# Hybrid SSD and attention encoder layer on eight cores: new order of the last minima, the k copy and the first state product in the near steps

## The diff under test

Four things in the near steps, and a renaming. (1) VectorE takes the minima of the last pair of the convolution phase at the start of slot 0, ahead of k's copy, where they stood behind it. (2) k's copy from PSUM is split: VectorE copies rows 0 to 63, and then ScalarE, after VectorE's half, rows 64 to 127; ScalarE does this between the exponentials of the first and the second pair of the convolution phase. (3) The copy of the last q unit goes from ScalarE to VectorE. (4) On TensorE the first state product of tile u = 1 moves from the end of slot 2 to slot 3, behind that slot's scores and ahead of its projection; the second one stays behind slot 3's projection. Five semaphores of the dt chain become one.

```diff
--- before.py
+++ after.py
@@ -210,10 +210,11 @@
     s_pf = [sem("pj_free%d" % b) for b in range(2)]
     s_cf2 = [sem("conv_free%d" % b) for b in range(4)]
     s_dtf, s_cvb, s_bw = sem("dt_free"), sem("conv_bias"), sem("bw")
+    s_kh = sem("k_first_half")
     s_halo, s_xst = sem("halo"), sem("xbc_store")
 
-    s_u, s_e, s_l, s_dt, s_a, s_ahi, s_r, s_alo, s_dtc = (
-        sem("u"), sem("e"), sem("l"), sem("dt"), sem("a"), sem("ahi"), sem("r"), sem("alo"), sem("dtc"))
+    s_u, s_e, s_l, s_asp, s_alo, s_dtc = (
+        sem("u"), sem("e"), sem("l"), sem("a_split"), sem("alo"), sem("dtc"))
     s_cs, s_cc, s_dd, s_ex, s_cex, s_ln, s_dtd, s_bi = (
         sem("cs"), sem("cc"), sem("dd"), sem("ex"), sem("cex"), sem("ln"), sem("dtd"), sem("bi"))
     s_wp, s_wT, s_cst = sem("W_parts"), sem("W_transposed"), sem("cs_store")
@@ -821,15 +822,18 @@
             for s in range(nslots(t)):
                 for q in qslot(t, s):
                     pe_qk(q)
+                for cc, s0 in owned(t):
+                    if s - s0 == 3:
+                        pe_st(cc, 1, 0)
                 if s in pu:
                     pe_unit(t, pu[s])
                 for cc, s0 in owned(t):
-                    if 1 <= s - s0 <= 6:
-                        u = 1 if s - s0 <= 3 else 0
-                        if s - s0 in (1, 4):
-                            pe_xT(cc, u)
-                        else:
-                            pe_st(cc, u, (s - s0 - 2) % 3)
+                    if s - s0 in (1, 4):
+                        pe_xT(cc, 1 if s - s0 == 1 else 0)
+                    if s - s0 == 3:
+                        pe_st(cc, 1, 1)
+                    if s - s0 in (5, 6):
+                        pe_st(cc, 0, s - s0 - 5)
                 if c == NF - 1:
                     if s in (1, 3):
                         pe_xTf(c, 1 if s == 1 else 0)
@@ -908,6 +912,16 @@
         ac.wait_ge(s_qk, max(0, min(2 * NP, 16 * (2 * (t - NF) - 2))))
         ac.activation(QT[t % 2][:, :, 2 * b:2 * b + 2, :], bank(t, n)[:].rearrange("p (a u s) -> p u a s", a=2, u=2),
                       AF.Copy, scale=0.125).then_inc(freesem(t, n), 1)
+
+    def ac_k(t):
+
+        s0 = tile_of(t, 0) % 6
+        ac.wait_ge(*done(t, "k"))
+        ac.wait_ge(s_xz, 3)
+        ac.wait_ge(s_qk, max(0, min(2 * NP, 16 * (2 * (t - NF) - 3))))
+        ac.wait_ge(s_kh, t - (NF - 1) + 1)
+        ac.activation(KTz[64:128, 1, :, s0 * 128:s0 * 128 + 256],
+                      bank(t, "k")[64:128].rearrange("p (a b) -> p a b", a=2), AF.Copy).then_inc(freesem(t, "k"), 1)
 
     def ac_silu(c, b):
         n = "c%d" % b
@@ -997,13 +1011,17 @@
             for s in range(nslots(t) + 1):
                 for H in esslot(t, s):
                     ac_es(H)
-                for q in pslot(t, s):
+                for q in pslot(t, s)[:1]:
+                    ac_p(q)
+                if s in pu and pu[s] == "k":
+                    ac_k(t)
+                for q in pslot(t, s)[1:]:
                     ac_p(q)
                 if t == NS and 17 <= s <= 20:
                     ac_z(0, s - 17)
                 if s in pu and pu[s] in ("x4", "x1", "x3"):
                     ac_xp(t, int(pu[s][1]))
-                if s in pu and pu[s] in ("q1", "q3"):
+                if s in pu and pu[s] == "q1":
                     ac_q(t, int(pu[s][1]))
                 if t < NS:
                     if s == 4:
@@ -1080,11 +1098,8 @@
         dv.wait_ge(*done(t, "k"))
         dv.wait_ge(s_xz, 3)
         dv.wait_ge(s_qk, max(0, min(2 * NP, 16 * (2 * (t - NF) - 3))))
-        for par in range(2):
-            r = slice(par * 64, par * 64 + 64)
-            m = dv.tensor_copy(KTz[r, par, :, s0 * 128:s0 * 128 + 256],
-                               bank(t, "k")[r].rearrange("p (a b) -> p a b", a=2))
-        m.then_inc(freesem(t, "k"), 1)
+        dv.tensor_copy(KTz[0:64, 0, :, s0 * 128:s0 * 128 + 256],
+                       bank(t, "k")[0:64].rearrange("p (a b) -> p a b", a=2)).then_inc(s_kh, 1)
 
     def dv_v(t, u):
         n = "v%d" % u
@@ -1114,18 +1129,18 @@
         if own(t):
             dv.wait_ge(s_bi, t - NF)
         dv.scalar_tensor_tensor(out=dtv[:], in0=tsm[:], scalar=0.0, in1=usm[:], op0=ALU.max,
-                                op1=ALU.add).then_inc(s_dt, 1)
-        dv.wait_ge(s_dt, t + 1)
+                                op1=ALU.add).then_inc(s_asp, 1)
+        dv.wait_ge(s_asp, 4 * t + 1)
         dv.tensor_tensor(asm[:].rearrange("p (a b) -> p a b", a=2), dtv[:].rearrange("p (a b) -> p a b", a=2),
-                         A_bc[:].unsqueeze(1).to_broadcast([128, 2, 32]), ALU.mult).then_inc(s_a, 1)
-        dv.wait_ge(s_a, t + 1)
+                         A_bc[:].unsqueeze(1).to_broadcast([128, 2, 32]), ALU.mult).then_inc(s_asp, 1)
+        dv.wait_ge(s_asp, 4 * t + 2)
         dv.wait_ge(s_cs, t)
-        dv.tensor_copy(ahi[:], asm[:]).then_inc(s_ahi, 1)
+        dv.tensor_copy(ahi[:], asm[:]).then_inc(s_asp, 1)
         if own(t):
             dv.tensor_scalar(dtc[:], dtv[:], 1e-18, None, ALU.max, ALU.bypass).then_inc(s_dtc, 1)
-        dv.wait_ge(s_ahi, t + 1)
-        dv.tensor_tensor(asm[:], asm[:], ahi[:], ALU.subtract).then_inc(s_r, 1)
-        dv.wait_ge(s_r, t + 1)
+        dv.wait_ge(s_asp, 4 * t + 3)
+        dv.tensor_tensor(asm[:], asm[:], ahi[:], ALU.subtract).then_inc(s_asp, 1)
+        dv.wait_ge(s_asp, 4 * t + 4)
         dv.tensor_copy(alo[:], asm[:]).then_inc(s_alo, 1)
 
     def dv_cs(t):
@@ -1256,6 +1271,9 @@
             pu = dict(punits(t))
             c = t - 2
             for s in range(nslots(t)):
+                if s == 0 and att(t):
+                    for q in qconv(t - 1)[4:5]:
+                        dv_max(q)
                 for H in oslot(t, s):
                     dv_rd(H)
                 for cc, s0 in owned(t):
@@ -1300,7 +1318,7 @@
                 n = pu.get(s, "")
                 if n in ("x0", "x2", "x5"):
                     dv_xp(t, int(n[1]))
-                elif n in ("q0", "q2"):
+                elif n in ("q0", "q2", "q3"):
                     dv_q(t, int(n[1]))
                 elif n == "k":
                     dv_k(t)
@@ -1309,7 +1327,7 @@
                 elif n == "dt":
                     dv_dtsum(t)
                 if s == 0 and att(t):
-                    for q in qconv(t - 1)[4:5] + qslot(t, 0):
+                    for q in qslot(t, 0):
                         dv_max(q)
                 if s == 11 and t < NF:
                     dv_dec(t)
```

## The program it belongs to

```
h = rms_norm(x, norm_in_g)
z, xbc, dt, q, k, v, ga = split(h @ w_in)
xbc = silu(depthwise_conv5(xbc) + conv_b);  xs, B, C = split(xbc)
y = ssd(xs, dt_f, A_f, B, C) + reversed ssd(..., dt_b, A_b, ...) + d_skip * xs   # chunks of 128
y_ssd = rms_norm per group of (y * silu(z))
# attention: 16 q heads, 4 kv heads of 64, 128-query blocks that see 384 keys
logits = q k^T / 8 + t5_bias (or -1e30);  m = max(max(logits), sink)
p = exp(logits - m);  o = (p @ v) / (sum(p) + exp(sink - m))
y_attn = rms_norm(o * silu(ga))
out = rms_norm(x + concat(y_ssd, y_attn) @ w_out)
```

## Where the time went without the edit

| | |
|---|---|
| time, median of 3 runs | 1687.63 us (1684.38 to 1688.38) |
| span of the profiled execution, slowest core | 1680.8 us |
| PE busy | 1473.3 us, 88% of the span |
| DVE busy | 1222.7 us, 73% |
| ACT busy | 1165.9 us, 69% |
| POOL busy | 660.5 us, 39% |
| PE / DVE / ACT busy between 500 and 600 us (near steps) | 92.28 / 81.56 / 84.59 us of 100 |
| the same between 700 and 800 us | 90.90 / 81.38 / 83.86 us of 100 |
| granted TensorE clock in both stretches | 1.00 |

### Profiler output for the unedited kernel

The page is one execution under the profiler, slowest core; times in us unless marked ns, Lnnn a source line. Parts: engine busy times, 40 slices in busy tenths (PEclk is TensorE's granted clock), DMA queues, the critical chain, the costliest instruction groups (busy, mean ns, idle before and its releaser), DMA issues.

```text
span 1680.8 us, 53275 instructions; the slowest of 8 cores (1670.4 to 1680.8 us)
## 1 busy us (share of the span) xinstructions
PE 1473.3 (88%) x15728; PEld 1001.0 (60%) x15728; DVE 1222.7 (73%) x2961; ACT 1165.9 (69%) x2633; POOL 660.5 (39%) x838
## 2 busy tenths in 40 slices
PE   0688888889998999998889966899999999999996
PEld 0477777777777777777777743444444444444443
DVE  2467665448887888887778764787888887888884
ACT  4566666548888888888887763566666666666764
POOL 2001110001222222222222222577777777777775
PEclk9799999999999999999999987999999999999997
DMA  8799997248999899999999799766766776777763
GB/s 235 203 204 265 280 278 182 61 95 164 200 202 193 196 206 208 196 197 198 195 193 175 156 231 216 220 167 163 183 179 181 182 173 164 183 180 189 178 163 100
DMA packets 489060, 316.62 MB, mean 188 GB/s; under 512 B 417712, under 2 KB 424208, under 8 KB 488080
## 3 DMA queue, kind: packets, MB, share of 16 engines
q1 hardware_dynamic: 488784, 313.22, 80.1%
HBM read 139.60 MB, written 72.88 MB: 126 GB/s over the span
## 4 chain that ended last, share of the span: by engine, by line
PE 50%; issue 12%; DVE 10%; DMA 9%; ACT 9%; SPq 7%; POOL 1%; DVEq 1%; ACTq 0%; POOLq 0%
PE PJ L590 18%; PE PJ L1599 9%; PE PJ L1617 5%; PE QP L752 4%; DMA pT<-P 4%; SPq L472 3%; PE QP L1658 3%; DMA xf<-x 3%; DVE Lt L1812 3%; PE PX L658 2%; PE PX L774 2%; PE QP L658 2%; PE QP L1645 2%; DVE y L1850 2%; DMA stg<-w_in 1%
## 5 line engine op out<-in xcount | busy, mean ns | idle before, releaser
L590 PE MATMUL PJ<-hT,w_sb 128*128 128x256 bf16 x4128 | 498.6, 276 | 22.5 <-ACT xpad L902 8.2
L590 PEld LDWEIGHTS PJ<-hT,w_sb 128*128 128x128 bf16 x4128 | 400.0, 99 | 88.4 <-issue 30.9
L935 ACT ACTIVATE P<-LG,nm 128x384 bf16<-128x384 f32 (+1 forms) x512 | 306.3, 600 | 81.0 <-DMA pT<-P 50.9
L1185 DVE CUSTOM_DVE_ANT_0 LG<-QP,biasQ_sb,nsk 128x384 f32<-128x384 f32 (+1 forms) x512 | 287.8, 607 | 71.9 <-PE QP L752 61.1
L1599 PE MATMUL PJ<-wzg,hTc 128*128 128x512 bf16 x1024 | 246.8, 384 | 0.0
L1617 PE MATMUL PJ<-wo,catT 128*128 128x512 bf16 x1024 | 243.2, 382 | 0.4 <-DMA catT<-catbf 0.4
L1812 DVE SCALAR_TENSOR_TENSOR Lt<-QP,CBm 128x512 bf16<-128x512 f32 x256 | 175.5, 686 | 59.8 <-ACT QP L1721 52.1
L1599 PEld LDWEIGHTS PJ<-wzg,hTc 128*128 128x128 bf16 x1024 | 98.4, 98 | 115.6 <-issue 10.9
L1617 PEld LDWEIGHTS PJ<-wo,catT 128*128 128x128 bf16 x1024 | 99.0, 98 | 113.3 <-issue 4.0
L1721 ACT ACTIVATE QP<-QP 128x512 f32<-128x512 f32 x256 | 149.3, 584 | 16.9 <-PE QP L1658 16.8
L752 PE MATMUL QP<-KTz,QT 128*128 128x384 bf16 (+2 forms) x672 | 129.6, 292 | 19.3 <-DVE nm L1185 11.2
(11 more groups left out here) (165 smaller groups left out, 2940.2 us busy)
## 6 DMA issues: line engine op xcount, KB each, us to landing
xf<-x SPq DMA_DIRECT2D x64, 512.0 KB, 5.7
xr<-x SPq DMA_DIRECT2D x32, 512.0 KB, 4.6
os<-ob SPq DMA_DIRECT2D x31, 512.0 KB, 3.8
oc<-os SPq DMA_DIRECT2D x31, 512.0 KB, 5.4
out<-fin SPq DMA_DIRECT2D x31, 512.0 KB, 3.5
stg<-w_in SPq DMA_DIRECT2D x24, 512.0 KB, 6.5
xbcs<-xbcT SPq DMA_DIRECT2D x32, 384.0 KB, 5.2
xbc<-xbcs SPq DMA_DIRECT2D x32, 384.0 KB, 4.0
```

What stands on the lines that cost most here:

```text
L590: m = pe.matmul(out[:, c * 256:(c + 1) * 256].rearrange("p (a b) -> p a b", a=2), w_sb[:, kc, col + c * 128:col + (c + 1) * 128], hT[t % 3 ...
L935: ac.activation(P4[g % 3][:, (q % 2) * 2 + par, c0:384], LG[q % 4][:, par, c0:384], AF.Exp, scale=-1.0, bias=nm[m % 2][:, h:h + 1], accum_ ...
L1185: dv.tensor_tensor_reduce(out=LG[q % 4][:, par, c0:384], in0=QK[2 * (q % 2) + par][:, c0:384], in1=biasQ[:, h, c0:384], scale=-1.0, scalar ...
```

## Forecast, written ahead of the run

TensorE, about 91% busy, was taken to set the pace; 1.9 - 0.7 = 1.2 us in each of 14 steps, about +16 us, less one or two for idle time elsewhere, gave 1702 us, between 1684 and 1716.

## On the chip

New time over old: 1.0238, so slower.

The changed kernel took 1726.38 us (median), against 1688.01 us for the kernel before in the same comparison. The ratio is 1.0238, with a 95% interval of 1.022 to 1.0255: about 38 us slower by the medians, 40 by the ratio. Lines and sums from the traces are those of core 5 unless another core is named.

The account below looks back on a forecast made before the run.

Parts of the forecast that it names:

- The direction: The whole kernel: slower by over 0.3% with chance 0.71, within 0.3% 0.13, faster by over 0.3% 0.16.
- the chain: Near-step start: minima wait for exponentials ending 692.81; k's halves, next exponentials queue behind; scaled x tile 2.3 us later.
- the sum: Near steps: 1.9 us mean delay less 0.7 us regained, 1.2 us in each of 14 steps, about +16 us.
- the predicted delay: TensorE's first state product: its scaled x tile 2.3 us later, about 1.9 us in the mean after partial hiding.
- The expectation that followed from it: Early minima with k's copy whole on VectorE: half of the loss goes, 1696 to 1714 us.
- Given back: Convolution phase: without the last q copy ScalarE starts SiLUs earlier; a 0.65 us wait mostly goes, 0.7 us a step.
- The named way to the other side: Slot 0: exponentials come early enough that minima fill VectorE's 1.67 us idle time ahead of k's copy; about 1675 us.
- soften the loss in a third of the steps: Where TensorE waits for transposed probabilities anyway, about a third of the steps, some 1.3 us of delay is hidden.

## Afterwards

### Why the prediction had the cause and missed the size

The main cause, outright: the minima moved ahead of k's copy wait for exponentials that end about 1 us after k's projection is ready in its bank, and with k's copy split, ScalarE waits behind them (25.6 us in 12 waits of about 2.1 us between 500 and 1000 us) with the very exponentials that the next minima need. That opens about 3 us of gaps on TensorE at the start of each near step, where one of 1.5 us stood before, and behind the gaps, in nine of thirteen steps on core 5, its clock is at the lower level for some 5 us. The kernel took 1726.38 us against 1688.01. With the minima back behind the copy it took 1688.31, with the whole copy on VectorE 1688.62, and with a fifth logit buffer, so that the minima need not wait, 1689.68: each of the three links, taken away alone, takes the whole loss away, within intervals of at most 0.4% (7 us) to either side.

1. **The direction and the chain were right.** The prediction said that the last pair's minima could not use VectorE's idle time, since their logit buffer is freed only by an exponential that ends 1 us after k's projection is ready, and that k's two halves and the next exponentials would queue behind them. It put the scaled x tile 2.3 us later. It ended 9.9 to 10.1 us after the start of the k unit in most steps, 7.4 us before the change: 2.5 us later.

2. **What failed: the sum had no term for TensorE's clock.** It counted 1.2 us in each of 14 steps, 16 us, and gave 1702 us, at most 1716. With matmuls that add zeros put into the gaps, and the chain left as it was, the kernel took 1705.02 us (ratio 1.0082 to the kernel before, 0.82% or 14 us; by the medians 19 us). That is the size of the predicted sum. The other 21 us by the medians (26 by the ratios) came back with the clock, which was 0.94 over 500 to 1000 us with the change and 1.00 with the gaps filled. The changed kernel's own trace parts the loss the same way. With the same chain, steps that keep the full clock take 41.8 to 42.1 us, against 40.7 before the change: 1.3 us, where the prediction had 1.2. Nine of thirteen steps on core 5 show a fall of the clock, and those take about 2.0 us more. In one of them the granted clock was 0.50 for about 5 us, and 16 matmuls that take 1.91 us took 3.62. The Trainium skill, "TensorE: Matmul & The Clock Gate", section "HAM oscillation — how this bites in real kernels", describes such a loop, in which a wait in each iteration makes the next one start at the lower clock. The trace agrees in part: the clock was 0.50 behind the gaps of the step shown and 1.00 some 5 us on, but here it was three waits of about 1 us in place of the one long wait of that example, and four of thirteen steps kept the full clock. The rows before the change gave no ground to leave such a term at nothing: they had the clock at 1.00 with 1.5 us of waiting at that place, and the predicted delay was to more than double it.

3. **The parts do not add up; they act together.** The prediction's chain held both the early minima and the split copy, which was right, but it did not say what either would cost alone. The expectation that followed from it, half of the loss for the early minima with the whole copy on VectorE, was wrong: that kernel took 1688.62 us. There, k's bank is late too (the second v unit waits 10.8 us for it in 11 steps, 11.4 in 12 with the change), but ScalarE's exponentials run on, the scaled x tile is about 1.0 us later and not 2.5, and the clock stays at 0.99.

4. **"Given back" was too large.** The prediction took 0.7 us a step, some 10 us, for ScalarE's earlier SiLUs. The last q unit on VectorE and the later state product, alone, made the kernel 2 to 4 us faster (1684.74 us against 1686.48; ratio 0.9977, 0.9959 to 0.9995). The waits for the SiLUs, 4.8 us between 500 and 1000 us, vanish from the profile, but the wait for the transposed probabilities grows, by 2.0 us on core 5 and by 4.8 to 10.7 us on the other three cores of its die. How much of the gain is due to which of the two moves was not measured.

5. **The named way to the other side does not give its gain here.** The prediction held that minima that fit into VectorE's idle time would give 1675 us. With a fifth logit buffer they do, TensorE's wait for the scaled x tile falls from 18.3 to 7.3 us between 500 and 1000 us, and the time is 1689.68 us (ratio 1.001, 0.9971 to 1.005). The gain turned into a new wait: that for the transposed probabilities' DMA grew from 7.0 to 27.9 us. The prediction had used this wait only to soften the loss in a third of the steps; it caps the gain as well. (This kernel also has the split copy and the two small moves.)

What stays open: why the clock falls in some of these steps and not in others with the same waits. And the lower clock does not always cost time: with only the minima back behind k's copy it was 0.96 or 0.97 over 500 to 1000 us and the kernel took 1688.31 us. TensorE was busy there 14 us more than before the change for the same number of matmuls, and waited about as much less.

### What to carry to other kernels

Before work is moved ahead into an engine's idle time, look up every semaphore that it waits for: if one is released later than the idle time ends, the work does not fill the gap but carries it to everything queued behind, and a hand-over to a second engine carries it on to that engine's queue. When a change lengthens a recurring wait of TensorE, add a term for its clock, read from the granted clock of that stretch, and test it by filling the gap. And when a wait is to be removed, find the next one on the same path first, here a DMA transpose, whose wait grew from 7.0 to 27.9 us.

### What the runs showed of the hardware

The clock fell behind gaps of about 1 us each, though not every time. In one step of the changed kernel three waits of 0.89, 1.10 and 1.19 us, with short matmuls between them, were followed by about 5 us at 0.50 and then full clock; in another, waits of 0.96, 1.10 and 1.35 us were followed by 1.00. On core 5 nine of thirteen such steps show a fall. With 48 matmuls of 128 columns, which add zeros, put into the three gaps of each step, the mean clock was 1.00 over 500 to 1000 us: matmuls of zero data kept the clock up here, and more work on TensorE made the kernel 21 us faster (1705.02 us against 1726.38).

With only k's copy put back on VectorE, one step's waits were 0.98 us for k's bank and 1.35 us for the scaled x tile, the clock stayed at 1.00 in that step, and the mean over 500 to 1000 us was 0.99.
